# A two-pass transformer layer on eight cores: output product gated by token block, attention and conv pieces reordered, last half tile finished on two more engines

**Profile.** The page is one execution under the profiler, slowest core; times in us unless marked ns, Lnnn a source line. Parts: engine busy times, 40 slices in busy tenths (PEclk is TensorE's granted clock), DMA queues, the critical chain, the costliest instruction groups (busy, mean ns, idle before and its releaser), DMA issues.

```text
span 1367.7 us, 27541 instructions; the slowest of 8 cores (1355.7 to 1367.7 us)
## 1 busy us (share of the span) xinstructions
PE 1284.6 (94%) x9680; PEld 725.3 (53%) x9680; DVE 592.4 (43%) x1610; ACT 532.2 (39%) x1430; POOL 322.5 (24%) x435
## 2 busy tenths in 40 slices
PE   1799999999999899999999999999999989999997
PEld 1465554555654565565445655555655446666443
DVE  0356676385226322223473477646721722222125
ACT  2545666454116411113352377645511631111012
POOL 1103454210336100001221255432033510000121
PEclk9999999999999999999999999999999999999999
DMA  9916555578651533864528354457334063344223
GB/s 172 226 35 136 109 108 101 105 182 154 124 93 32 93 62 66 155 149 102 133 107 164 72 123 94 99 118 201 63 67 80 10 119 68 64 78 92 49 57 125
DMA packets 36259, 143.07 MB, mean 105 GB/s; under 512 B 7385, under 2 KB 9433, under 8 KB 26389
## 3 DMA queue, kind: packets, MB, share of 16 engines
q0 software_dynamic: 12432, 83.65, 35.0%
q1 hardware_dynamic: 23693, 57.67, 15.2%
HBM read 193.56 MB, written 11.40 MB: 150 GB/s over the span
## 4 chain that ended last, share of the span: by engine, by line
PE 79%; DMA 6%; ACT 5%; DVE 4%; issue 4%; POOL 1%; SPq 1%; DVEq 0%; POOLq 0%; ACTq 0%
PE psum_all L754 24%; PE psum_all L699 17%; PE psum_all L772 11%; PE psum_all L617 6%; DMA wsl<-wg 6%; PE psum_all L482 5%; PE psum_all L636 4%; PE psum_all L723 2%; PE psum_all L567 2%; ACT arena L901 2%; DVE hT L1160 1%; PE psum_all L583 1%; DVE arena L1268 1%; ACT arena L812 1%; POOL arena L1658 1%
## 5 line engine op out<-in xcount | busy, mean ns | idle before, releaser
L754 PE MATMUL psum_all<-hT,wsl 128*128 128x384 bf16 x2112 | 346.8, 327 | 9.7 <-DMA wsl<-wg 5.8
L754 PEld LDWEIGHTS psum_all<-hT,wsl 128*128 128x128 bf16 x2112 | 206.5, 98 | 148.4 <-issue 13.9
L1486 DVE TENSOR_TENSOR arena<-psum_all,arena 128x384 bf16<-128x384 f32 x132 | 73.5, 558 | 265.6 <-PE psum_all L754 259.8
L772 PE MATMUL psum_all<-wsl,arena 128*128 128x512 bf16 x792 | 172.9, 379 | 0.0
L1042 ACT ACTIVATE arena<-psum_all 128x384 bf16<-128x384 f32 x132 | 64.7, 492 | 267.5 <-PE psum_all L754 263.6
L1606 POOL TENSOR_TENSOR arena<-arena 128x384 bf16<-128x384 f32 (+2 forms) x152 | 125.9, 849 | 141.1 <-DVE arena L1275 141.1
L901 ACT ACTIVATE arena<-arena 128x193 f32<-128x193 f32 x288 | 127.6, 445 | 78.0 <-DVE arena L1268 77.8
L299 POOL DMA_DIRECT2D wsl<-wg x68 | 37.4, 551 | 504.8 <-PE psum_all L754 245.6
L699 PE MATMUL psum_all<-hT,wsl 128*128 128x384 bf16 x768 | 141.2, 327 | 4.1 <-DMA wsl<-wg 2.0
L617 PE MATMUL psum_all<-hT,wsl 128*128 128x416 bf16 (+2 forms) x768 | 142.8, 331 | 0.1
L699 PE MATMUL psum_all<-arena,wsl 128*128 128x384 bf16 x768 | 141.5, 327 | 0.0
(11 more groups left out here) (119 smaller groups left out, 1312.2 us busy)
## 6 DMA issues: line engine op xcount, KB each, us to landing
wsl<-wg POOLq DMA_DIRECT2D x68, 1024.0 KB, 10.4
arena<-xp SPq DMA_DIRECT2D x34, 512.0 KB, 11.1
wsl<-wd POOLq DMA_DIRECT2D x8, 1408.0 KB, 10.3
yp<-arena SPq DMA_DIRECT2D x16, 512.0 KB, 2.7
arena<-arena SPq DMA_DIRECT2D x64, 78.2 KB, 2.1
arena<-arena SPq DMA_DIRECT2D x64, 78.2 KB, 2.1
arena<-arena SPq DMA_DIRECT2D x64, 78.1 KB, 3.3
arena<-arena SPq DMA_DIRECT2D x64, 78.1 KB, 3.2
```

What stands on the lines that cost most here:

```text
L754: m = nc.tensor.matmul(ps[:, 0:384], lhsT=v[:, kc, c0:c0 + 128], rhs=self.hT[:, kc, n0:n1], start=(kc == 0), stop=(kc == 7))
L772: m = nc.tensor.matmul(bank[t][:, :], lhsT=self.actT[:, 11 * kh + kc, 128 * t:128 * t + 128], rhs=v[:, kc, :], start=(kh == 0 and kc == 0) ...
L1486: i = nc.vector.tensor_tensor(out=self.actT[:, 2 * gi + fc, n0:n1], in0=self.bank(key)[:, 0:384], in1=self.sgs[turn % 2], op=ALU.mult)
```

**Old kernel.**

| what | value |
|---|---|
| profiled execution | 1369.22 us, span of its slowest core 1367.7 us (cores 1355.7 to 1367.7 us) |
| granted TensorE clock by core | 0.992 to 0.998 |
| TensorE matmuls busy | 1284.6 us, 94% of the span |
| VectorE, ScalarE, GpSimd busy | 592.4 (43%), 532.2 (39%), 322.5 us (24%) |
| DMA | 143.07 MB, mean 105 GB/s |
| last chain by engine | PE 79%, DMA 6%, ACT 5%, DVE 4%, issue 4% |
| output product and second norm, pass 0 | 408.96 us (first matmul) to about 459.8 us (up blocks at full pace) |
| last matmul ends | 1358.1 us |

**Reference program.**

```python
h    = rmsnorm(x, norm1_g) * (1 + sc1) + sh1
proj = h @ w_in                       # q | k | v | GLU input | gates a, b
att  = windowed attention(q, k, v)    # bias by distance, a sink per head
y_a  = att @ w_attn_out
z    = a * sigmoid(g)
y_b  = silu(layernorm(depthwise_conv(z) + dw_b)) @ w_conv_out
x    = x + gt1 * ((g_a * y_a + g_b * y_b) @ w_out)
h2   = rmsnorm(x, norm2_g) * (1 + sc2) + sh2
gate, up = split(h2 @ w_ffn_up)
x    = x + gt2 * ((silu(gate) * up) @ w_ffn_down)
y    = rmsnorm(x, final_g)            # new k, v and conv caches are outputs too
```

**Modification.** Six edits in one. (1) The output product walks the same (tile, half) pairs, but TensorE waits only for the block of three tiles that it reads (`t // 3`) instead of for the last block; it has 6 PSUM banks in rotation and the transposes 2 (5 and 3 before), and so have the first four up blocks. (2) GpSimd issues the loads of up1 and up2 before its additions of tile 8 instead of after them. (3) The inverse of the sums of attention step n is taken in step n + 1, behind that step's minimum. (4) The first piece of GLU work is issued ahead of the waits at the start of the attention. (5) The convolution of chunk 5 moves ahead of the GLU blocks of chunk 7; that of chunk 7 goes behind block ("a", 1, 0), and the statistics behind ("a", 1, 1); the layer norm pieces run two blocks later. (6) The last half tile of pass 1 (512 columns of tile 8) is added on VectorE instead of GpSimd; its first half is squared and multiplied by the final gain earlier, and the two scaled halves are written by VectorE and ScalarE and stored by two transfers.

```diff
@@ -360,15 +360,18 @@
 
 
         order = []
+        y = lambda c: [(("y", c, bi), 8 * (512, 512, 160)[bi]) for bi in range(3)]
         for c in range(8):
+            if c == 7:
+                order += y(5)
             for bi in range(3):
                 width = NB_Z[bi][1] - NB_Z[bi][0]
                 order += [(("g", c, bi), width * 8), (("a", c, bi), width * 8)]
             if c >= 1:
                 order += [(("z", c - 1, 0), 512)]
-            if c >= 2:
-                order += [(("y", c - 2, bi), 8 * (512, 512, 160)[bi]) for bi in range(3)]
-        order += [(("z", 7, 0), 512)] + [(("y", 6, bi), 8 * (512, 512, 160)[bi]) for bi in range(3)]
+            if 2 <= c < 7:
+                order += y(c - 2)
+        order += [(("z", 7, 0), 512)] + y(6)
         halves = 2 * (len(self.attention_steps()) + 3)
         total = sum(cost for _, cost in order)
         out = [[] for _ in range(halves)]
@@ -377,6 +380,10 @@
             out[min(halves - 1, int(spent * halves / total))].append(piece)
             spent += cost
         return out
+
+    def out_order(self):
+
+        return [(t, gi) for t in range(9) for gi in range(2)]
 
     def up_order(self):
 
@@ -588,14 +595,18 @@
                                                  tile_position=(0, 64 * h), skip_group_check=True)
             m.then_inc(done.sem, done.count(("o", s, n)))
 
-        for e in ("act", "dve"):
-            pe.wait_ge(self.sig(e + "_proj"), ("end", s))
-        pe.wait_ge(self.sig("dve_pro"), "hm")
-        pe.wait_ge(self.sig("d_Vc"), (s, 1))
         for n in range(ns + 3):
+            if n == 0:
+
+                for piece in pieces[0]:
+                    self.pe_piece(s, *piece)
+                for e in ("act", "dve"):
+                    pe.wait_ge(self.sig(e + "_proj"), ("end", s))
+                pe.wait_ge(self.sig("dve_pro"), "hm")
+                pe.wait_ge(self.sig("d_Vc"), (s, 1))
             if n < ns:
                 scores(n)
-            for piece in pieces[2 * n]:
+            for piece in pieces[2 * n] if n else []:
                 self.pe_piece(s, *piece)
             if n >= 3:
                 values(n - 3)
@@ -655,11 +666,11 @@
     def gated_sequence(self, s):
 
 
-        order = [("a", 0, bi) for bi in range(3)] + [("y", 7, bi) for bi in range(3)] + [("stats", 0, 0)]
+        order = [("a", 0, bi) for bi in range(3)] + [("a", 1, 0)] + [("y", 7, bi) for bi in range(3)] + [("a", 1, 1), ("stats", 0, 0), ("a", 1, 2)]
         extra = [("row", 0, 0), ("row", 0, 1), ("mod", 3, 0), ("mod", 3, 1), ("mod", 4, 0), ("mod", 4, 1)]
         for which in ("a", "b"):
             for c in range(8):
-                if (which, c) != ("a", 0):
+                if (which, c) not in (("a", 0), ("a", 1)):
                     order += [(which, c, bi) for bi in range(3)]
                 if s == 0 and c % 2 == 1 and extra:
                     order.append(extra.pop(0))
@@ -704,33 +715,31 @@
     def pe_out_and_norm2(self, s):
         nc, pe = self.nc, self.pe
         done = self.sig("pe_out")
-        pe.wait_ge(self.sig("pool_gate"), (s, 7, 2))
-
         def transposes(t):
             pe.wait_ge(self.sig("dve_out"), ("xn", s, t))
-            ps = self.claim(self.ring(5, 3), ("ht", s, t), self.sig(other(t) + "_out")).bitcast(BF16)
+            ps = self.claim(self.ring(6, 2), ("ht", s, t), self.sig(other(t) + "_out")).bitcast(BF16)
             for c in range(8):
                 m = nc.tensor.transpose(out=ps[:, c * 128:(c + 1) * 128], in_=self.xnb2[t % 4][:, c * 128:(c + 1) * 128],
                                         identity=self.identb[:, :])
             m.then_inc(done.sem, done.count(("ht", s, t)))
 
-        for t in range(9):
-            for gi in range(2):
-                v = self.weight(s, f"wo{gi}")
-                key = ("wo", s, gi, t)
-                ps = self.claim(self.ring(0, 5), key, self.sig("dve_out"))
-                for kc in range(8):
-                    m = nc.tensor.matmul(ps[:, :], lhsT=self.M[:, kc, 128 * t:128 * t + 128], rhs=v[:, kc, :], start=(kc == 0), stop=(kc == 7))
-                m.then_inc(done.sem, done.count(key))
-                if t == 8:
-                    self.slot_used(s, f"wo{gi}", done, key)
-            if t >= 2:
+        for t, gi in self.out_order():
+            v = self.weight(s, f"wo{gi}")
+            key = ("wo", s, gi, t)
+            pe.wait_ge(self.sig("pool_gate"), (s, 7, t // 3))
+            ps = self.claim(self.ring(0, 6), key, self.sig("dve_out"))
+            for kc in range(8):
+                m = nc.tensor.matmul(ps[:, :], lhsT=self.M[:, kc, 128 * t:128 * t + 128], rhs=v[:, kc, :], start=(kc == 0), stop=(kc == 7))
+            m.then_inc(done.sem, done.count(key))
+            if t == 8:
+                self.slot_used(s, f"wo{gi}", done, key)
+            if (t >= 2 and gi == 1):
                 transposes(t - 2)
-        self.pe_up_block(s, 0, 5)
-        self.pe_up_block(s, 1, 5)
+        self.pe_up_block(s, 0, 6)
+        self.pe_up_block(s, 1, 6)
         transposes(7)
-        self.pe_up_block(s, 2, 5)
-        self.pe_up_block(s, 3, 5)
+        self.pe_up_block(s, 2, 6)
+        self.pe_up_block(s, 3, 6)
         transposes(8)
 
     def pe_ffn_up(self, s):
@@ -965,7 +974,7 @@
                 self.act_gate(s, kind, c, i)
                 if kind == "a":
 
-                    for k in self.ln_after(3 * c + i - 4):
+                    for k in self.ln_after(3 * c + i - 6):
                         self.act_ln(s, *k)
 
     def act_gate(self, s, which, c, bi):
@@ -1054,10 +1063,36 @@
                     self.act_norm1_finish(1, t - 1)
             if s == 0 and turn == 16:
                 self.act_norm1_finish(1, 9)
-            if turn >= 9:
+            if (s, turn) == (1, 16):
+                self.act_last_half(done, 0, self.sig("pool_down"))
+            if (s, turn) == (1, 17):
+                self.act_last_half(done, 1, self.sig("dve_down"))
+            elif turn >= 9:
                 t = turn - 9
                 act.wait_ge(self.sig("pool_down"), ("x1", s, 1, t))
                 self.act_square(self.X1[:, t, :], self.sqb, self.stat_slot(3, s, t), done, (s, t))
+
+    def act_last_half(self, done, ch, by):
+
+        act, nc = self.act, self.nc
+        k = self.stat_slot(3, 1, 8)
+        act.wait_ge(by, ("x1", 1, ch, 8))
+        act.wait_ge(*self.last_square)
+        self.last_square = (done, ("sq", 1, 8, ch))
+        i = nc.scalar.activation(out=self.sqb[:, 0:512], in_=self.X1[:, 8, 512 * ch:512 * ch + 512], func=AF.Square,
+                                 accum_out=self.stat[:, 0, k + ch:k + ch + 1])
+        i.then_inc(done.sem, done.count(("sq", 1, 8, ch)))
+        if ch == 1:
+            act.wait_ge(done, ("sq", 1, 8, 1))
+            act.wait_ge(self.sig("dve_down"), "half")
+            i = nc.scalar.activation(out=self.stat[:, 1, k:k + 1], in_=self.stat[:, 0, k + 1:k + 2], func=AF.Sqrt, scale=1.0 / D,
+                                     bias=self.stat[:, 2, k + 1:k + 2])
+            i.then_inc(done.sem, done.count(("rt", 1, 8)))
+            act.wait_ge(self.sig("dve_down"), ("rc", 1, 8))
+            act.wait_ge(self.sig("dve_down"), ("xf", 1))
+            x = self.xsl[0][:, 512:1024]
+            i = nc.scalar.activation(out=x, in_=x, func=AF.Copy, scale=self.stat[:, 2, k:k + 1])
+            i.then_inc(done.sem, done.count(("y", 1, 8)))
 
 
 
@@ -1283,10 +1318,10 @@
         for n in range(ns + 3):
             if n < ns:
                 minimum(n)
+            if 1 <= n <= ns:
+                inverse(n - 1)
             if 2 <= n < ns + 2:
                 evacuate(n - 2)
-            if n < ns:
-                inverse(n)
             for half in range(2):
                 for piece in pieces[2 * n + half]:
                     self.dve_piece(s, *piece)
@@ -1362,7 +1397,7 @@
             else:
                 self.dve_gated(s, kind, c, i)
                 if kind == "a":
-                    for k in self.ln_after(3 * c + i - 3):
+                    for k in self.ln_after(3 * c + i - 5):
                         self.dve_ln(s, *k)
 
     def dve_stats(self, s):
@@ -1441,7 +1476,6 @@
                 dve.wait_ge(self.sig("pe_out"), ("ht", s, t))
                 self.dve_scale_shift(self.bank(("ht", s, t)).bitcast(BF16), t, 8, s, 2, 3, done, ("ht", s, t))
 
-        turn = 0
         dve.wait_ge(self.sig("gt_landed"), (s, 0))
 
         def normalise(t):
@@ -1449,19 +1483,17 @@
                 dve.wait_ge(self.sig("pe_out"), ("ht", s, t - 4))
             self.dve_normalise(self.X1[:, t, :], self.xnb2[t % 4], self.stat_slot(2, s, t), self.sig("act_out"), ("rt", s, t), done, (s, t))
 
-        for t in range(9):
-            for gi in range(2):
-                key = ("wo", s, gi, t)
-                if turn >= 2:
-                    dve.wait_ge(self.sig("pool_out"), ("x1", s, gi, t - 1))
-                dve.wait_ge(self.sig("pe_out"), key)
```

(82 more changed lines are left out.)

**Outcome.** New time over old: 0.9956, so close to no change.

The changed kernel takes 1366.1 us (median of 6 runs, 1364.99 to 1368.01) against 1374.0 us before: ratio 0.9956, 95% interval 0.9945 to 0.9967, so 0.44% or about 6 us faster. The ratio is of fast runs only: two of the six runs before, at 1394.9 and 1488.8 us, were slow ones and lift that median. The forecast was 1358 us.

What follows compares the result with a forecast made beforehand. The prediction took TensorE, busy for 94% of the span, to bound the kernel. Its terms, 10 + 3.5 + 3 + 1.5 = 18 us, less 2.5 for waits that only move, gave 1358 us, range 1351 to 1366.

Steps and rivals of the forecast that it cites:

- The output product: Output product through the first up blocks: waits for gated block, weights and ScalarE shrink, about 12 us together, leaving 10.
- the helpers' pace: Output product: the chain of helpers, 8.7 us for two tiles, TensorE's own pace about the same, may give back 2 us.
- The sixth bank lets the third up block run without waiting for ScalarE: Up blocks at the output product: the wait for ScalarE loses some 2.5 of 3.2 us.
- Attention: Attention: half of the 4.2 us wait from the later inverse, and 1.5 us for the piece issued ahead; 3.5 us in the sum.
- taking the inverse of the sums one step later: Attention: cuts the loop from ScalarE's sum to VectorE's next minimum, counted as half of 4.2 us.
- the GLU piece issued ahead of the start: Start of the attention: the piece issued ahead of it gives 1.5 us more.
- The end of the convolution: End of the convolution: wait for shifted copies goes, 1.5 us, and about 1.5 us of small waits around the statistics.
- waits that only move: Whole sum: 2.5 us taken off, since the layer norm now ends right at the first "b" block.
- The tail: Behind the last matmul: last full-width multiply (1.28 us), addition and square are halved or leave GpSimd, 1.5 us.
- The strongest rival: Attention: later inverse delays GpSimd's product and transposes in all 72 steps by some 0.25 us, giving 1376 us; slower 0.03.

**Why the prediction missed: the time saved in the output product went to a PSUM bank.**

The prediction was 1358 us, range 1351 to 1366, by a sum of 18 us less 2.5; the kernel took 1366.1 us, just above the range. The direction was right and the sum was over twice what came.

**The main cause.** PSUM, where TensorE writes, has 8 banks here, and a block of matmuls first waits until its bank is free. The edits of the output product gave the transposes of the second norm two banks where they had three. With that, in pass 0 (each core goes through the layer twice, passes 0 and 1) up block 4, the fifth of the FFN up product, claims the very bank that holds the transposes of tile 8, though it needs nothing of tile 8: TensorE stands 5.09 us for ScalarE, which empties the bank, and the granted clock then stays at half (0.50 in the stretch 462 to 466 us), which costs 2.3 us more. In pass 1 block 5 loses 1.2 us alike. With nothing but the start of the bank rotation moved, the kernel took 1356.5 us, a ratio to the kernel before of 0.9894 instead of 0.9956, so 8.5 us less; the stages account for 8.8 us: from the first output matmul to block 4 of pass 0 53.0 to 47.8 us, the rest of the up product 167.4 to 165.1 us in pass 0 and 162.6 to 161.3 us in pass 1. In size that is the whole miss: without the collision the gain is about 14.5 us, where the sum said 15.5. That it fits so well is in part luck, since other terms were wrong both ways, as the steps below show.

**Step by step.**
- The output product would give 12 us, 2 of them given back by the helpers' pace. The parts came: the waits for the last gated block (4.1 us) and for weights (5.8 us) are gone, the load of up1 left at 442.69 and not 449.25 us, and with the rotation moved the stretch from the first output matmul to block 4 fell from 50.5 and 52.8 to 47.8 us; with about 2 us at the start of each product that is some 12 us. The 2 us given back did not show. The failed step is "The sixth bank lets the third up block run without waiting for ScalarE": the wait it names did fall, from 3.2 to 1.0 us, but the sum counted what the sixth bank gives to the product and put at nothing what its loss does to the transposes and to the next user of the bank, which cost 8.5 us. The diff showed it: a pool of 3 became 2, and another rotation over all 8 banks starts right behind.
- Was the collision there before, hidden behind the wait for weights? In pass 0 it was not: tile 8 held bank 5, and block 4's claim of banks 6 and 7 met only tiles 6 and 7, which were free by then; TensorE stood there 1.94 us, but for the weights of up1. It came with the smaller pool. In pass 1 it was: block 5 claimed tile 8's bank already, but block 4 stood 3.85 us for weights, and by the time of block 5 ScalarE was done. So the smaller pool made the large collision; that the small one was laid bare by the earlier load is read from bank numbers and timelines, and no run tested it.
- The clock was left out of the sum. In the timelines some stops of TensorE had a price behind them: 2.3 us behind the 5.1 us stop, about 1.5 us behind those at the start of the attention in pass 1. The Trainium skill, TensorE: Matmul & The Clock Gate, "What's actually happening", says that the array has two clock states, set by how busy it has lately been; by that rule a stop like the one of 5.1 us costs more than itself, and the granted clock of 0.50 behind it agrees. The kernel before showed such a price too: behind its stop of 3.85 us in pass 1 the clock was 0.79 and 0.78 in the two stretches from 1108 to 1116 us.
- Attention would give 3.5 us: 2 from taking the inverse of the sums one step later, 1.5 from the GLU piece issued ahead of the start. With the inverse alone put back the kernel took 1367.8 us, a ratio of 0.9974, so the later inverse is worth about 2.5 us, of which the stage times show 1.4. The mechanism was right but not free: the waits for the minimum fell from 7.0 us with the old order to 0.9 us, yet 2.0 us at the same matmuls are now put down to the inverse behind it and 2.4 us of waits for GpSimd's product are new, 5.3 us in all. In pass 1 the first transposes wait 1.5 us at the fill of the pipeline, the clock drops to 0.59, and the stage gains nothing (148.2 against 147.9 us). The piece issued ahead was not run by itself. In pass 1 both attention edits together show no gain: projections and attention took 198.6 us with them and the convolution's old order, 198.4 us with none of the attention's and convolution's edits.
- The end of the convolution would give 3 us, half from the wait for shifted copies and half from small waits around the statistics. With its edit undone the kernel took 1362.0 us, a ratio of 0.9937, so the edit costs about 2.6 us; the intervals overlap, but the gated stage of pass 1 is 2.6 us longer with it on every core. This step was wrong in sign. The copies' wait shrank from 1.5 to 0.5 us, but the statistics' waits for other engines stayed at 1.8 us in all, the layer norm pieces, two blocks later, made the first "b" block wait 1.5 us in pass 1, and a transpose behind the GLU blocks of the last chunk now waits 0.8 us in each pass for VectorE. The prediction had seen the layer norm's and booked it with 2.5 us under waits that only move.
- The tail would give 1.5 us and gave 0.4. The chain behind the last gate multiply did shorten by 1.2 us, but VectorE takes tile 7's final multiply ahead of it (1.28 us) and starts it 0.8 us later than before. The store halved gained 0.8 us and not half: 3.3 us for 512 KB, 2.5 us for each of two 256 KB. The Trainium skill, DMA: Bandwidth & Descriptors, "Anatomy of one DMA — SWDGE (gpsimd) path", gives a transfer a fixed cost of about 2.0 us plus its bytes at 436 GB/s; by that an estimate is 3.2 and 2.6 us, and these two measured times agree, though they are of SyncE's stores and the page speaks of GpSimd's.
- The strongest rival, a later inverse that delays the transposes in all 72 steps, did not come: it does so only at the fill.
- The parts measured, 12, 2.5, -2.6 and 0.4 us, add up to some 12 us, where the kernel with the rotation moved gained 14.5 us; the 2 us between them are within the intervals of these runs and stay open.

The output product's edits alone, on the kernel before, gave 1365.5 us, a ratio of 0.9961, the same as all six together within the intervals: by the two runs with one edit undone, the inverse's gain and the convolution's loss cancel.

**What to carry to other kernels.**

When a change moves buffers from one pool to another, list who holds each buffer at the hand-over to the next stage and which order they come free in: a rotation does not ask whether a buffer is free, and one block can wait for a tile that it never reads. A wait "for an engine's output" in the profile may be a wait for the buffer, not for the data; compare what the matmul reads with what its bank held. Where one wait goes, look for what it covered: the weights' wait of pass 1 covered such a claim. A long stop of TensorE can cost more than its length: here one of 5.1 us cost 7.4 us, while one of 1.94 us at the same place, before the change, left the clock at full.

**What the runs showed of the hardware.**

- The granted clock fell to half during a stop of 5.09 us and came back only some microseconds after TensorE had resumed: 37 matmuls took 8.47 us instead of 6.0. It fell as well, on seven of eight cores, behind three shorter stops (0.9, 1.1 and 1.5 us, between 775 and 784 us), with 0.34 us between the last two, and that cost about 1.5 us. With the inverse put back, three stops of 0.9, 1.1 and 1.2 us there, 3.9 and 2.6 us apart, left it full on all cores; so did two of 1.0 and 1.2 us in the kernel before.
- ScalarE scaling tile 8 in 16 pieces of 128x64 took 4.84 us, 0.30 us each, where 8 pieces of 128x128 take 2.89 us, 0.36 us each: the same data, and half the size saves little per piece. That is part of why the bank of tile 8 comes free so late; in 8 pieces it would be free about 2 us earlier, an estimate from these two times that no run tested. The line of the 8 pieces, from the changed kernel's timeline:

```profile
444.29 2.89 ACT L831 ACTIVATE hT<-psum_all,modT 128x128 bf16<-128x128 bf16 x8
```
